# A transformer layer's output projections as seven half-size products per phase, with the first activations loaded from ScalarE's queue

## The chip, the core and the metric

The kernel runs on one core of a Trainium2 chip. The metric is the device time of one execution in microseconds (us), from the first to the last instruction and what lies around them. TensorE multiplies (PE in the profile, its weight loads PEld), VectorE (DVE), ScalarE (ACT) and GpSimd (POOL) work element by element, SyncE (SP) issues DMAs; ScalarE can issue them too. Each engine takes its instructions in order and waits on semaphores.

## The reference

One encoder layer over two sequences of 1024 and 512 tokens with 1024 features, in float32. The normed input is projected (`w_in`) for two branches, a bidirectional mLSTM and a grouped attention with rotary positions; what the change touches is behind them:

```python
y_m = (h_mem * sigmoid(o_m) * silu(z_m)) @ w_mo          # 1024 x 1024
y_a = (att * silu(z_a)) @ w_ao                           # 1024 x 1024
merged = sigmoid(g_m) * y_m + sigmoid(g_a) * y_a
out = rmsnorm(x + merged @ w_out, norm_final)            # for all 1536 tokens
```

## The kernel before, in words

Four stages follow each other, with a barrier between them: `project` (tiles named `a_`), `attend` (`t_`), `mlstm` (`m_`) and `finish` (`f_`). Only `finish` and its plan `finish_plan` change. When it begins, the gated outputs of the two branches, `g_mem` and `g_att` (features x tokens), and the gates sigmoid(g), in `p_feat`, lie in HBM.

TensorE multiplies in a format that keeps fewer bits than float32, so each operand is split: ScalarE copies it into `..._hi` (rounded), another engine subtracts that from the original into `..._lo`, and each product of 128 x 128 by 128 x 512 is three matmuls, hi x hi, hi x lo and lo x hi, summed in PSUM (`product`, lines 106 to 108).

`finish` has three phases. Phase 0 is `w_mo` by `g_mem`, phase 1 `w_ao` by `g_att`, both with features as rows of the result and 24 tiles of 128 x 512 (3 chunks of tokens, 2 halves of the weight's columns, 4 blocks). Phase 2 is the merged result by `w_out`, with 128 tokens as rows: 12 tiles of tokens by 2 halves of features. Each tile takes 8 steps of 128 along the inner dimension, 24 matmuls.

SyncE issues every load and store, in the order of `finish_plan` (a list sorted by ticks, of which only the order counts). A weight half of 512 columns comes in two loads of 1 MB into one buffer `raw` (L2026), each held until the one before has been split; activations come in pieces of 512 KB into two buffers (L2033). ScalarE makes the hi parts (L2102 weights, L2112 activations). GpSimd makes the lo parts (L2086 weights, L2091 activations), but VectorE those of the first activation chunk (L2125). VectorE takes each tile from PSUM, multiplying it by its gate (L2132 and L2139); the result of phase 0 is stored to `part` and loaded again in phase 1, where VectorE adds it (L2142). In phase 2 VectorE adds x to a tile (L2156), ScalarE squares and sums it (L2117), and a short chain to and fro (L2162 mean, L2119 root, L2165 reciprocal, L2167 scaling) ends in the store of 128 tokens.

Before `finish`, `project` already works by seven products of half size, with matmuls of 384 and of 256 columns; its sums and evacuations on VectorE are 768 or 1024 elements wide.

Of the kernel before, what the change touches and what calls it, by code (L numbers as in the profile page):

```python
# [4 lines left out]
F32 = mybir.dt.float32  # L5
# [1891 lines left out]
QBUFS = 3  # L1897
PHASES = 3
PER_PHASE = CB * 2 * NCH
QS = 2 * NCH  # L1900


def finish_plan():

    plan = []

    def at(tick, kind, *n):
        plan.append((tick, len(plan), kind, n))

    at(-5.0, "weights", 0, 0)  # L1910
    at(-4.9, "rows", 0, 0, 0)
    at(-4.8, "rows", 0, 0, 1)
    at(-4.7, "weights", 0, 1)
    at(-4.6, "rows", 0, 0, 2)
    at(-4.5, "rows", 0, 0, 3)
    at(-4.4, "weights", 1, 0)
    at(-1.0, "gate", 0)
    at(-0.5, "weights", 1, 1)
    at(0.0, "gate", 1)
    at(0.5, "gate", 2)  # L1920
    for i in range(ACT_PCS):
        at(1.0 + i, "rows", 0, 1, i)
        at(5.0 + i, "rows", 0, 2, i)
        at(9.0 + i // 2, "rows", 1, 0, i)
        at(13.0 + 2.1 * (i // 2), "rows", 1, 1, i)
        at(18.5 + 10.0 * (i // 2), "rows", 1, 2, i)
    for phase in (1, 2):
        end = PER_PHASE * phase
        for h, tick in enumerate((-10.0, -2.9)):
            at(end + tick, "weights", 2 * phase, h)  # L1930
        for h, tick in enumerate((-1.8, 1.2)):
            at(end + tick, "weights", 2 * phase + 1, h)
    for q in range(2 * QS):
        if q < QS:
            at(4 * q + 4.9, "store part", q)
        if q >= QBUFS:
            late = 0.0 if q < QS + QBUFS else 3.6
            at(4 * (q - QBUFS) + 6.2 + late, "gate", q)
    for m in range(PER_PHASE):
        at(PER_PHASE + m - 1.3, "add", m)  # L1940
    plan.sort()
    return plan


def finish(nc, x, p_feat, g_mem, g_att, w_mo, w_ao, w_out, norm_final, part, y):
# [6 lines left out]
    with Scope(nc, "f") as sc:  # L1952
        act_hi = sc.sb("act_hi", [P, KT, T], F32R)
        act_lo = sc.sb("act_lo", [P, KT, T], F32R)
        w_hi = sc.sb("w_hi", [P, 2, KT, UNIT], F32R)
        w_lo = sc.sb("w_lo", [P, 2, KT, UNIT], F32R)
        raw = sc.sb("raw", [P, KT // 2, UNIT])
        act_raw = [sc.sb(f"act_raw{b}", [P, 2, CH]) for b in range(2)]
        add = sc.sb("add", [P, 2, CH])
        stage = sc.sb("stage", [P, QBUFS, 4, CH])  # L1960
        stat = sc.sb("stat", [P, 2, 4])
        acc = [sc.pb(f"acc{b}", [P, CH]) for b in range(NB)]

        xt = [a[:].rearrange("p a b -> p (a b)") for a in act_raw]
        yt = [stage[:, 0, 2 * b:2 * b + 2, :].rearrange("p a b -> p (a b)") for b in range(2)]
        gain = add[:].rearrange("p a b -> p (a b)")

        raw_loaded = sc.sem("raw_loaded")
        w_hi_made, w_lo_made = sc.sem("w_hi_made"), sc.sem("w_lo_made")
        act_loaded = sc.sems("act_loaded", 2)  # L1970
        act_hi_made = sc.sem("act_hi_made")
        act_lo_made = sc.sems("act_lo_made", 2)
        acc_full = sc.sem("acc_full")
        evacuated = sc.sems("evacuated", NB)
        gate_loaded, part_stored = sc.sems("gate_loaded", QBUFS), sc.sems("part_stored", QBUFS)
        add_loaded, gated = sc.sems("add_loaded", 2), sc.sem("gated")
        x_loaded, gain_loaded = sc.sems("x_loaded", 2), sc.sem("gain_loaded")
        summed, squared, mean_made, root_made, rstd_made, normed = (sc.sem(n) for n in (
            "summed", "squared", "mean_made", "root_made", "rstd_made", "normed"))
        y_stored = sc.sems("y_stored", 2)  # L1980
        weights = (w_mo, w_ao, w_out)
        sources = (g_mem, g_att)

        firsts = [(c, slot, j) for c in range(NCH) for slot in range(2) for j in range(CB)]
        seconds = [(t, h) for h in range(2) for t in range(BLK)] + [(t, h) for t in range(BLK, TT) for h in range(2)]
        second_no = {th: 2 * PER_PHASE + n for n, th in enumerate(seconds)}


        def unit(n, ks=range(KT)):
            return [("w", n, 0, k) for k in ks]  # L1990

        def chunk(s, c, pieces=range(ACT_PCS)):
            return [("a", s, c, i) for i in pieces]

        lower, upper = range(KT // 2), range(KT // 2, KT)
        splits = (unit(0, lower) + chunk(0, 0, (0, 1)) + unit(0, upper) + chunk(0, 0, (2, 3)) + unit(1)
                  + chunk(0, 1) + chunk(0, 2) + chunk(1, 0) + chunk(1, 1) + unit(2) + unit(3) + chunk(1, 2)
                  + chunk(2, 0) + chunk(2, 1) + unit(4) + unit(5) + chunk(2, 2))

        def fview(ap):  # L2000
            return ap.rearrange("(b p) t -> p b t", p=P)

        def piece_no(s, c, i):
            return (s * NCH + c) * ACT_PCS + i
# [4 lines left out]
        def source(s, c, i):  # L2009

            if s < 2:
                return act_raw[piece_no(s, c, i) % 2][:]
# [243 lines left out]
```

## Time and profile before

| | us |
|---|---|
| device time, median of 3 runs (2481.43 to 2484.13) | 2481.69 |
| profiled execution, span from first to last instruction | 2479.4 |
| TensorE busy in the span | 2293.3 (92%) |
| VectorE busy | 1598.3 (64%) |
| ScalarE busy | 1221.5 (49%) |
| GpSimd busy | 1143.1 (46%) |
| first DMA of `finish` | at 2058.22 |

The profile lists no time of the profiled execution apart from its span. Busy time says how long an engine had an instruction in it; an instruction that has been issued and is held up by another engine counts as busy too. The granted clock is TensorE's, as a share of 2.4 GHz. A row of the order of time with "x4" is four instructions in a row, with their time together.

### The profile page before, as it was taken

The numbers are of one execution on the slowest core, as the hardware profiler recorded it, in microseconds if no ns is written. First come the engines' busy times: TensorE is split into PE (matmuls) and PEld (weight loads), VectorE is DVE, ScalarE is ACT, GpSimd is POOL, SyncE is SP. The second block draws the span as 40 slices with busy tenths as digits, with TensorE's granted clock in tenths as the row PEclk, the third lists the DMA queues.
The fourth block names the chain that finished last, engine by engine and source line by source line (L and its number), as shares of the span: only waits on it lengthen the run. The fifth ranks groups of instructions, "written<-read, shape, count | busy, mean of one in ns | idle before, by whom it ended". The sixth has DMA issues, their size and how long they took to land. (4 is left out here: it accounts for less than half of the span.)

```text
span 2479.4 us, 38165 instructions
## 1 busy us (share of the span) xinstructions
PE 2293.3 (92%) x14261; PEld 2105.2 (85%) x14261; DVE 1598.3 (64%) x2159; ACT 1221.5 (49%) x1956; POOL 1143.1 (46%) x626
## 2 busy tenths in 40 slices
PE   5999999999999999999969998989689995999998
PEld 5999999999999999999957777777578884888887
DVE  5566786767657667776548887888588872113222
ACT  4234653455533564345437887878578762220121
POOL 1455555545345545655437777777400003443420
PEclk9999999999999999999989999999899997999999
DMA  3334444465634444444352322321245525663332
GB/s 129 120 117 150 132 156 150 140 215 180 223 120 137 138 133 148 151 155 159 115 178 86 94 92 82 94 71 33 61 149 165 160 78 186 221 208 99 126 120 85
DMA packets 203457, 331.88 MB, mean 134 GB/s; under 512 B 10288, under 2 KB 96144, under 8 KB 203280
## 3 DMA queue, kind: packets, MB, share of 16 engines
q1 hardware_dynamic: 177712, 275.57, 34.2%
q10 hardware_dynamic: 25568, 54.01, 5.8%
q8 instruction: 104, 1.70, 0.3%
q14 instruction: 73, 0.60, 0.1%
HBM read 223.18 MB, written 106.37 MB: 133 GB/s over the span
## 5 line engine op out<-in xcount | busy, mean ns | idle before, releaser
L623 POOL TENSOR_TENSOR a_w_lo<-a_raw,a_w_hi 128x1024 fp32r<-128x1024 f32 (+1 forms) x152 | 394.3, 2595 | 321.6 <-ACT a_w_hi L960 321.4
L1082 PE MATMUL a_acc<-a_w_hi,a_act_hi 128*128 128x256 f32 (+1 forms) x1512 | 435.1, 288 | 11.2 <-DVE a_stage L794 8.5
L1083 PE MATMUL a_acc<-a_w_lo,a_act_hi 128*128 128x256 f32 (+1 forms) x1512 | 430.6, 285 | 0.0
L1084 PE MATMUL a_acc<-a_w_hi,a_act_lo 128*128 128x256 f32 (+1 forms) x1512 | 430.5, 285 | 0.0
L1082 PE MATMUL a_acc<-a_act_hi,a_w_hi 128*128 128x384 f32 x1120 | 381.7, 341 | 16.4 <-DVE a_stage L794 12.1
L1084 PE MATMUL a_acc<-a_act_hi,a_w_lo 128*128 128x384 f32 x1120 | 376.0, 336 | 0.0
L1083 PE MATMUL a_acc<-a_act_lo,a_w_hi 128*128 128x384 f32 x1120 | 375.8, 336 | 0.0
L1783 POOL TENSOR_TENSOR t_prob<-t_prob,t_rsum 128x1024 f32<-128x1024 f32 (+1 forms) x192 | 308.2, 1609 | 126.0 <-DVE t_rsum L1803 126.0
L960 ACT ACTIVATE a_w_hi<-a_raw 128x1024 fp32r<-128x1024 f32 (+1 forms) x190 | 201.4, 1060 | 330.8 <-PE a_acc L1084 324.0
L1082 PEld LDWEIGHTS a_acc<-a_w_hi,a_act_hi 128*128 128x128 f32 x1512 | 292.3, 193 | 13.1 <-issue 9.6
L1083 PEld LDWEIGHTS a_acc<-a_w_lo,a_act_hi 128*128 128x128 f32 x1512 | 292.2, 193 | 0.0
L1084 PEld LDWEIGHTS a_acc<-a_w_hi,a_act_lo 128*128 128x128 f32 x1512 | 292.1, 193 | 0.0
L794 DVE TENSOR_TENSOR a_stage<-a_parts,a_acc 128x768 f32<-128x768 f32 (+2 forms) x152 | 144.2, 948 | 164.1 <-PE a_acc L1084 163.8
L1082 PEld LDWEIGHTS a_acc<-a_act_hi,a_w_hi 128*128 128x128 f32 x1120 | 211.4, 189 | 20.8 <-issue 15.9
L2086 POOL TENSOR_TENSOR f_w_lo<-f_raw,f_w_hi 128x512 fp32r<-128x512 f32 x48 | 63.7, 1357 | 354.1 <-ACT f_w_hi L2102 354.1
L1799 DVE TENSOR_REDUCE t_nmax<-t_scr 128x1 f32<-128x1024 f32 (+1 forms) x192 | 199.4, 1039 | 35.7 <-PE t_scr L1862 35.5
L1809 DVE TENSOR_TENSOR t_pt_lo<-t_flip,t_pt_hi 128x512 fp32r<-128x512 f32 x320 | 206.9, 680 | 18.3 <-issue 10.3
L1862 PE MATMUL t_scr<-t_k,t_q 128*128 128x512 f32 x640 | 185.8, 406 | 29.7 <-DMA t_k<-stacks 19.5
L1830 ACT ACTIVATE t_prob<-t_scr,t_nmax 128x1024 f32<-128x1024 f32 (+1 forms) x192 | 187.5, 977 | 49.1 <-DVE t_nmax L1799 33.5
L1083 PEld LDWEIGHTS a_acc<-a_act_lo,a_w_hi 128*128 128x128 f32 x1120 | 211.5, 189 | 0.0
L1084 PEld LDWEIGHTS a_acc<-a_act_hi,a_w_lo 128*128 128x128 f32 x1120 | 211.2, 189 | 0.0
L1871 PE MATMUL t_flip<-t_ident,t_prob 128*128 128x128 f32 x1280 | 183.6, 277 | 25.5 <-DVE t_pt_lo L1809 25.3
(217 smaller groups left out, 5045.5 us busy)
## 6 DMA issues: line engine op xcount, KB each, us to landing
a_raw<-w_in SPq DMA_DIRECT2D x56, 1024.0 KB, 5.3
p_feat<-a_stage ACTq DMA_DIRECT2D x40, 768.0 KB, 4.3
stacks<-a_guest SPq DMA_DIRECT2D x72, 256.0 KB, 2.7
a_raw<-w_in SPq DMA_DIRECT2D x32, 512.0 KB, 4.7
p_tok<-a_stage ACTq DMA_DIRECT2D x20, 768.0 KB, 3.6
t_q<-stacks SPq DMA_DIRECT2D x8, 1536.0 KB, 6.5
t_k<-stacks SPq DMA_DIRECT2D x16, 768.0 KB, 8.9
m_raw<-p_feat SPq DMA_DIRECT2D x24, 512.0 KB, 4.0
```

The source lines that it names most:

```text
L623: nc.gpsimd.tensor_sub(slot_of(w_lo, r, b), weights_of(r, b), slot_of(w_hi, r, b).bitcast(F32))\
L794: ins = nc.vector.tensor_add(out, known[:, :, skip:], a[:, :, skip:])
L960: nc.scalar.activation(slot_of(w_hi, r, b), weights_of(r, b), ACT.Copy).then_inc(hi_made, 1)
L1082: nc.tensor.matmul(out, s_hi, m_hi, start=begin, stop=False)
L1083: nc.tensor.matmul(out, s_hi, m_lo, start=False, stop=False)
L1084: last = nc.tensor.matmul(out, s_lo, m_hi, start=False, stop=end)
L1783: nc.gpsimd.tensor_mul(prob[n % 3][:, 0:w], prob[n % 3][:, 0:w], rsum[:, 1, n % 4:n % 4 + 1].to_broadcast([P, w])).then_inc(normed, 1)
L1799: nc.vector.tensor_reduce(out=nmax[:, n % 4:n % 4 + 1], in_=scr[n % 2][:, 0:w], axis=AX.X, op=ALU.max, negate=True).then_inc(max_made, 1)
L1809: nc.vector.tensor_sub(pt_lo[b][place(m, i)], flip[x % FLIPS][:], pt_hi[b][place(m, i)].bitcast(F32)).then_inc(lo_made[x % FLIPS], 1)
L1830: nc.scalar.activation(prob[n % 3][:, 0:w], scr[n % 2][:, 0:w], ACT.Exp, bias=nmax[:, n % 4:n % 4 + 1], accum_out=rsum[:, 0, n % 4:n % 4 + ...
L1862: ins = nc.tensor.matmul(scr[n % 2][:, i * CH:(i + 1) * CH], q_t[s][:, hd % 2, q * P:(q + 1) * P], k_t[s][:, part, keys], start=(part == 0 ...
L1871: ins = nc.tensor.transpose(flip[x % FLIPS][:, j, :], prob[n % 3][:, (4 * i + j) * P:(4 * i + j + 1) * P], ident[:])
```

## The change

Each phase's product is split along all three dimensions in halves. With the blocks of the activations a11, a12, a21, a22 (token half, inner half; 512 x 768 each) and of the weights b11, b12, b21, b22 (inner half, feature half; 512 x 512), seven products of half the size replace eight: F11 = a11 b11, F12 = a12 b21, F7 = (a11 - a21)(b22 - b12), F6, F5, F3 and F4 with further sums. VectorE makes the sums of activations in place ("a sum"), GpSimd those of weights ("b sum"). ScalarE makes all hi parts, GpSimd all lo parts of weights, VectorE all lo parts of activations. Operands lie in two sets of buffers, used in turn. All results of a phase are combined in two buffers `first` and `second`: ScalarE copies F11 from PSUM, and VectorE adds the others from PSUM, once or twice for each tile (`EVACUATIONS`). In phases 0 and 1 a product is 4 tiles of 128 x 768 with two halves of 384 columns; in phase 2 it is 6 tiles of 128 tokens x 512.

Phase 0 is now attention's (`w_ao`, `g_att`), phase 1 the mLSTM's. GpSimd multiplies by the gates ("gate"), 16 tiles of 128 x 768 a phase; VectorE adds the stored tiles of phase 0 to those of phase 1 ("merge"). Three quarters of the merged result go directly into the operand buffers of phase 2, one quarter through HBM. In phase 2 GpSimd adds x ("add rows", "add x"), and VectorE and ScalarE do the norm per tile of tokens.

Each engine has its own list of steps, sorted by ticks of one product. The loads of phase 0 are issued at once: the weights by SyncE, the first block in four pieces of 128 rows, and the activations by ScalarE, the first block in four pieces too, ahead of its first activation. In the first product the inner dimension is the outer loop. The diff, cut to what is spoken of:

```diff
+HT2 = T // 2
+HB = CH
+KB = KT // 2
+MT, ROWT = HB // P, HT2 // P
+PRODS = 7
+NPHASE = 3
+F11, F12, F7, F6, F5, F3, F4 = range(PRODS)
+BLOCKS = (F12, F5, F3, F4)
+EVACUATIONS = (0, 1, 1, 2, 2, 1, 1)
+A_ROLE = {F11: "a11", F12: "a12", F7: "a21", F6: "a21", F5: "a11", F3: "a21", F4: "a22"}
+B_ROLE = {F11: "b11", F12: "b21", F7: "b12", F6: "b12", F5: "b11", F3: "b22", F4: "b12"}
+A_SUMS, B_SUMS = (F7, F6, F5, F3), (F7, F6, F5, F4)
...
+        for j in range(PRODS):
+            g = base + j
+            for k in range(KB):
+                ready = g - (0.6 if g == PRODS * 2 else 0.93) + 0.1 * k
+                at("act", ready, "b high", g, k)
+                at("act", ready + 0.01, "a high", g, k)
+                at("pool", ready + 0.06, "b low", g, k)
+                at("dve", ready + 0.06, "a low", g, k)
+                if j in A_SUMS:
+                    at("dve", g - 1.38 + 0.09 * k, "a sum", g, k)
+                if j in B_SUMS:
+                    at("pool", g - 1.45 + 0.09 * k, "b sum", g, k)
+            for m in range(count):
+                done = g + (m + 1) / count
+                at("pe", g + m / count, "product", g, m)
+                if j == F11:
+                    at("act", done + 0.02, "copy", phase, m)
+                else:
+                    at("dve", done + 0.02, "evacuate", g, m)
+                if j == F12 and last:
+                    at("pool", done + 0.3, "add rows", m)
+                if j in BLOCKS and not last:
+                    n = BLOCKS.index(j) * MT + m
+                    late = 0.08
+                    at("pool", done + late, "gate", phase, n)
+                    if phase == 0:
+                        at("sp", done + 0.25, "store part", n)
+                    else:
+                        at("dve", done + 0.2, "merge", n)
+                        if j == BLOCKS[0]:
+                            at("sp", done + 0.3, "store merged", n)
+        if not last:
+            for n in range(len(BLOCKS) * MT):
+                use = base + BLOCKS[n // MT] + (n % MT + 1) / MT
+                at("sp", use - 0.75 if phase else use - 0.9, "load gate", phase, n)
+                if phase:
+                    at("sp", use - 0.5, "load part", n)
...
+    at("sp", -3.0, "load first")
+    for i, role in enumerate(("b21", "b12", "b22")):
+        at("sp", -2.0 + 0.1 * i, "load b", 0, role)
...
+        end = PRODS * phase
+        for tick, what, role in ((-1.6, "b", "b11"), (-1.5, "a", "a11"), (-1.45, "a", "a12"), (-1.3, "b", "b21"),
+                                 (-0.9, "a", "a21"), (-0.85, "b", "b22"), (0.02, "b", "b12"), (0.05, "a", "a22")):
+            if what == "b" or phase == 1:
+                at("sp", end + tick, f"load {what}", phase, role)
+    at("sp", PRODS * 2 - 1.35, "load merged")
+    base = PRODS * 2
+    at("sp", base + 0.6, "load rows")
+    for n in range(3 * ROWT):
+        if n < ROWT:
+            use = base + F6 + (n + 1) / ROWT + 0.15
+        else:
+            use = base + F5 + ((n - ROWT) // 2 + 1) / ROWT + 0.2 + 0.05 * (n % 2)
+        at("sp", use - 0.9, "load x", n)
+        at("pool", use, "add x", n)
+    at("sp", base + 4.9, "load gain")
+    for t in range(TT):
+        half, m = divmod(t, ROWT)
+        done = base + (F3 if half == 0 else F4) + (m + 1) / ROWT
+        at("act", done + 0.04, "square", t, 1)
+        at("act", done + 0.05, "square", t, 0)
+        at("dve", done + 0.12, "mean", t)
+        at("act", done + 0.13, "root", t)
+        at("dve", done + 0.14, "normalise", t)
+        at("sp", done + 0.2, "store y", t)
...
+                    if kind == "load first":
+                        for k in range(KB):
+                            sp.dma_start(b_raw[0][:, k, :], b_source(0, "b11")[:, k, :]).then_inc(b_head[k], 16)
...
+                    elif kind == "b low":
+                        g, k = n
+                        pool.wait_ge(b_hi_made, splits_made(g, k))
+                        nc.gpsimd.tensor_sub(b_lo[g % 2][:, k, :], b_rawk(g, k), b_hi[g % 2][:, k, :].bitcast(F32)).then_inc(b_lo_made, 1)
+                    elif kind == "gate":
+                        phase, i = n
+                        j, m = BLOCKS[i // MT], i % MT
+                        s = gate_slot(phase, i)
+                        pool.wait_ge(gate_loaded[s], gate_loads(phase, i))
+                        pool.wait_ge(evacuated, evacuations(PRODS * phase + j, m))
+                        src = {F12: piece(second, 0, m), F5: a_raw[a_place(0, "a11")][:, m, :],
+                               F3: piece(first, 0, m), F4: piece(second, 0, m)}[j]
+                        nc.gpsimd.tensor_mul(cut(s), cut(s), src).then_inc(gated, 1)
...
+                for k in range(KB):
+                    act.dma_start(a_raw[0][:, k, :], a_source(0, "a11")[:, k, :]).then_inc(a_head[k], 16)
+                for role in ("a12", "a21", "a22"):
+                    s = a_place(0, role)
+                    act.dma_start(a_raw[s][:], a_source(0, role)).then_inc(a_loaded[s], 16)
...
+                    elif kind == "a low":
+                        g, k = n
+                        dve.wait_ge(a_hi_made, splits_made(g, k))
+                        nc.vector.tensor_sub(a_lo[g % 2][:, k, :], a_rawk(g, k), a_hi[g % 2][:, k, :].bitcast(F32)).then_inc(a_lo_made, 1)
+                    elif kind == "evacuate":
+                        g, m = n
+                        phase, j = divmod(g, PRODS)
+                        dve.wait_ge(multiplied, tiles_done(g, m))
+                        one, two = (halves(piece(b, phase, m), phase) for b in (first, second))
+                        if j == F12:
+                            dve.wait_ge(copied, copies_made(phase, m))
+                            if phase:
+                                dve.wait_ge(gated, gates_made(phase - 1, 3 * MT + old_tile(phase, m)))
+                            nc.vector.tensor_add(two, one, bank(phase, m)).then_inc(evacuated, 1)
...
+                        elif j == F6:
+                            dve.wait_ge(evacuated, evacuations(g - 1, m))
+                            nc.vector.tensor_add(two, two, bank(phase, m)).then_inc(evacuated, 1)
+                            nc.vector.tensor_add(one, one, bank(phase, m)).then_inc(evacuated, 1)
...
+                        nc.vector.tensor_add(out, cut(s), cut(part_slot(i))).then_inc(merged, 1)
...
+                    elif kind == "normalise":
+                        t = n[0]
+                        dve.wait_ge(root_made, CREDIT + t + 1)
+                        nc.vector.reciprocal(stat[:, t, 4:5], stat[:, t, 3:4]).then_inc(rstd_made, 1)
+                        dve.wait_ge(rstd_made, CREDIT + t + 1)
+                        for h in range(2):
+                            out = out_piece(t, h)
+                            nc.vector.scalar_tensor_tensor(out=out, in0=out, scalar=stat[:, t, 4:5], in1=gain[:, h * CH:(h + 1) * CH],
+                                                           op0=ALU.mult, op1=ALU.mult).then_inc(normed, 1)
...
+                def triple(out, stat_hi, stat_lo, mov_hi, mov_lo, start, stop):
+                    nc.tensor.matmul(out, stat_hi, mov_hi, start=start, stop=False)
+                    nc.tensor.matmul(out, stat_hi, mov_lo, start=False, stop=False)
+                    return nc.tensor.matmul(out, stat_lo, mov_hi, start=False, stop=stop)
...
+                def feature_step(g, m, k, h):
+                    b, o, t = g % 2, slice(m * P, (m + 1) * P), slice(h * HT2 // 2, (h + 1) * HT2 // 2)
+                    return triple(acc[m][:, h, 0:HT2 // 2], b_hi[b][:, k, o], b_lo[b][:, k, o], a_hi[b][:, k, t], a_lo[b][:, k, t],
+                                  k == 0, k == KB - 1)
+
+                for k in range(KB):
+                    await_operands(0, k)
+                    for m in range(MT):
+                        for h in range(2):
+                            ins = feature_step(0, m, k, h)
+                        if k == KB - 1:
+                            ins.then_inc(multiplied, 1)
+                for _, _, kind, n in plan["pe"]:
+                    g, m = n
+                    if g == 0:
+                        continue
+                    phase = g // PRODS
+                    await_bank(g, m)
+                    for k in range(KB):
+                        if m == 0:
+                            await_operands(g, k)
+                        if phase < 2:
+                            for h in range(2):
+                                ins = feature_step(g, m, k, h)
+                        else:
+                            b, o = g % 2, slice(m * P, (m + 1) * P)
+                            ins = triple(bank(phase, m), a_hi[b][:, k, o], a_lo[b][:, k, o], b_hi[b][:, k, :], b_lo[b][:, k, :],
+                                         k == 0, k == KB - 1)
+                    ins.then_inc(multiplied, 1)
```

## Rows read from the trace of the kernel before

**Rows 1.** Order of time, start of `finish`: start us, us, engine, line, operation, tiles.

```profile
2058.22 0.37 SPq L2026 DMA_DIRECT2D f_raw<-w_mo  x1
2063.36 2.19 ACT L2102 ACTIVATE f_w_hi<-f_raw 128x512 fp32r<-128x512 f32 x4 [11.98 <-DMA f_raw<-w_mo]
2064.07 5.93 POOL L2086 TENSOR_TENSOR f_w_lo<-f_raw,f_w_hi 128x512 fp32r<-128x512 f32 x4 [275.03 <-ACT f_w_hi L2102]
...
2066.53 4.56 DVE L2125 TENSOR_TENSOR f_act_lo<-f_act_raw,f_act_hi 128x1024 fp32r<-128x1024 f32 x2 [17.86 <-ACT f_act_hi L2112]
2069.02 0.76 PE L106 MATMUL f_acc<-f_act_hi,f_w_hi 128*128 128x512 f32 x1 [18.27 <-DVE f_act_lo L2125]
...
2073.85 0.50 PE L108 MATMUL f_acc<-f_act_hi,f_w_lo 128*128 128x512 f32 x1
```

**Rows 2.** Order of time, end of `finish`.

```profile
2471.42 0.39 PE L108 MATMUL f_acc<-f_w_hi,f_act_lo 128*128 128x512 f32 x1
2471.85 0.69 DVE L2156 TENSOR_TENSOR f_stage<-f_act_raw,f_acc 128x512 f32<-128x512 f32 x1 [4.66 <-PE f_acc L108]
2472.61 1.06 ACT L2117 ACTIVATE f_act_raw<-f_stage 128x1024 f32<-128x1024 f32 x1 [9.31 <-DVEq L2160]
...
2474.41 1.29 DVE L2167 SCALAR_TENSOR_TENSOR f_stage<-f_stage,f_stat,f_add 128x1024 f32<-128x1024 f32 x1
2475.73 0.34 SPq L2076 DMA_DIRECT2D y<-f_stage  x1
```

**Rows 3.** Busy time by stretch of `finish`, with granted clock, DMA share and GB/s.

```profile
core 0: us, PE busy (x) PEld busy (x) DVE busy (x) ACT busy (x) POOL busy (x), PEclk, DMA share, GB/s
...
2075.00:2100.00 25.00, 18.97 (x77) 15.60 (x78) 6.62 (x5) 8.19 (x14) 12.18 (x9) 0.86 0.56 201
2100.00:2150.00 50.00, 50.00 (x222) 41.40 (x221) 6.19 (x9) 13.03 (x13) 31.28 (x16) 1.00 0.72 230
...
2300.00:2350.00 50.00, 50.00 (x222) 41.39 (x222) 14.63 (x16) 8.32 (x14) 25.14 (x16) 1.00 0.31 100
```

**Rows 4.** What TensorE waited for, 2040 to 2480: us in total, times, longest.

```profile
PE f_acc L106 <- DVE f_act_lo L2125: 25.0, 2, 18.3
```

**Rows 5.** Order of time, TensorE at 512 columns and full clock, 42 matmuls apart.

```profile
2089.03 0.39 PE L107 MATMUL f_acc<-f_act_lo,f_w_hi 128*128 128x512 f32 x1
...
2098.55 0.39 PE L107 MATMUL f_acc<-f_act_lo,f_w_hi 128*128 128x512 f32 x1
```

**Rows 6.** Order of time, TensorE in `project` at 384 columns, 12 matmuls apart.

```profile
380.00 0.33 PE L1082 MATMUL a_acc<-a_act_hi,a_w_hi 128*128 128x384 f32 x1
...
382.07 0.33 PE L1082 MATMUL a_acc<-a_act_hi,a_w_hi 128*128 128x384 f32 x1
```

**Rows 7.** Busy time by short stretches of the start, columns as in rows 3.

```profile
2072.00:2074.00 2.00, 2.00 (x6) 1.36 (x5) 0.00 (x0) 0.00 (x0) 0.00 (x0) 0.50 1.03 387
2074.00:2076.00 2.00, 0.35 (x2) 0.00 (x0) 0.00 (x0) 0.63 (x2) 0.00 (x0) 0.98 1.06 407
...
2078.00:2080.00 2.00, 0.00 (x0) 0.00 (x0) 1.46 (x1) 1.45 (x2) 2.00 (x3) 0.50 0.00 0
```

**Rows 8.** Order of time, VectorE's additions with two operands in SBUF.

```profile
2244.23 1.89 DVE L2142 TENSOR_TENSOR f_stage<-f_stage,f_add 128x512 f32<-128x512 f32 x1
...
2249.67 0.69 DVE L2142 TENSOR_TENSOR f_stage<-f_stage,f_add 128x512 f32<-128x512 f32 x1
...
2260.55 2.78 DVE L2142 TENSOR_TENSOR f_stage<-f_stage,f_add 128x512 f32<-128x512 f32 x1
```

**Rows 9.** Order of time, GpSimd's low parts.

```profile
2098.79 5.04 POOL L2086 TENSOR_TENSOR f_w_lo<-f_raw,f_w_hi 128x512 fp32r<-128x512 f32 x4 [5.79 <-ACT f_w_hi L2102]
...
2240.82 4.75 POOL L2091 TENSOR_TENSOR f_act_lo<-f_act_raw,f_act_hi 128x1024 fp32r<-128x1024 f32 x2 [3.20 <-ACT f_act_hi L2112]
2255.45 10.14 POOL L2091 TENSOR_TENSOR f_act_lo<-f_stage,f_act_hi 128x1024 fp32r<-128x1024 f32 x4 [9.88 <-ACT f_act_hi L2112]
```

**Rows 10.** Groups of VectorE by shape: busy us, mean ns, idle before.

```profile
L794 DVE TENSOR_TENSOR a_stage<-a_parts,a_acc 128x768 f32<-128x768 f32 x144 | 136.6, 949 | 158.7 <-PE a_acc L1084 158.4
...
L2139 DVE TENSOR_TENSOR f_stage<-f_stage,f_acc 128x512 f32<-128x512 f32 x24 | 16.5, 688 | 87.3 <-PE f_acc L108 87.3
```

More of the change, by code:

```diff
@@ L1964, in finish @@
[L1964 to L1993, printed above, removed]
@@ new lines, in finish @@
+        a_lo = [sc.sb(f"a_lo{i}", [P, KB, HT2], F32R) for i in range(2)]
+        b_hi = [sc.sb(f"b_hi{i}", [P, KB, HB], F32R) for i in range(2)]
+        b_lo = [sc.sb(f"b_lo{i}", [P, KB, HB], F32R) for i in range(2)]
+        first, second = sc.sb("first", [P, MT * HT2]), sc.sb("second", [P, MT * HT2])
+        tile = sc.sb("tile", [P, NTILE * HT2])
+        stat = sc.sb("stat", [P, TT, 5])
+        acc = [sc.pb(f"acc{i}", [P, 2, CH]) for i in range(MT)]
+        a_head, b_head = sc.sems("a_head", KB), sc.sems("b_head", KB)
@@ new lines, in finish, with a_place, a_rawk, b_rawk @@
+        gate_row = (R_GM + D, R_GM)
+        part_view = part.rearrange("(h m p) t -> h m p t", h=2, p=P)
+        def a_place(phase, role):
+            return A_PLACES[phase][role]
+        def a_rawk(g, k):
+            return a_raw[a_place(g // PRODS, A_ROLE[g % PRODS])][:, k, :]
+        def b_rawk(g, k):
+            return b_raw[B_PLACES[B_ROLE[g % PRODS]]][:, k, :]
+        def sums_made(js, g, k):
+            return CREDIT + (sum(j in js for j in range(g % PRODS)) + g // PRODS * len(js)) * KB + k + 1
@@ new lines, in stores_of, with cut, part_slot, piece @@
+        def stores_of(slot):
+            return CREDIT + 16 * sum(q % NTILE == slot for q in range(len(BLOCKS) * MT))
+        def cut(s):
+            return tile[:, s * HT2:(s + 1) * HT2]
+        def part_slot(n):
+            return GATES + n % (NTILE - GATES)
+        def piece(buffer, phase, m):
+            n = HT2 if phase < NPHASE - 1 else CH
+            return buffer[:, m * n:(m + 1) * n]
+        def halves(ap, phase):
+            return ap.rearrange("p (h t) -> p h t", h=2) if phase < NPHASE - 1 else ap
@@ new lines, in bank, with out_piece @@
+        def bank(phase, m):
+            return acc[m][:, :, 0:HT2 // 2] if phase < NPHASE - 1 else acc[m // 2][:, m % 2, :]
+        def out_piece(t, h):
+            half, m = divmod(t, ROWT)
+            if half == 0:
+                return piece(tile if h == 0 else first, 2, m)
+            return piece(second, 2, m) if h == 0 else piece(y22, 2, m)
+        y22 = a_raw[a_place(2, "a11")][:].rearrange("p a b -> p (a b)")
+        spare = a_raw[a_place(2, "a12")][:].rearrange("p a b -> p (a b)")
@@ new lines, in finish, with x_piece, a_source @@
+        gain, junk = spare[:, 0:D], [spare[:, D + CH * h:D + CH * (h + 1)] for h in range(2)]
+        x_cut = [tile[:, (GATES + i) * HT2:(GATES + i) * HT2 + CH] for i in range(3)]
+        def x_piece(n):
+            if n < ROWT:
+                return n, 1, first, evacuations(2 * PRODS + F6, n)
+            m, other = divmod(n - ROWT, 2)
+            return ROWT + m, 0 if other else 1, second if other else y22, evacuations(2 * PRODS + F5, m)
+        def a_source(phase, role):
+            t, k = A_PART[role]
+            return sources[phase][k * HB:(k + 1) * HB, t * HT2:(t + 1) * HT2].rearrange("(k p) t -> p k t", p=P)
```

550 lines of the change are left out of this document (326 added, 224 removed).

## The prediction

> **What bounds the kernel now.** I read the start and the end of the last stage in order of time, then the busy rows by stretch, then what TensorE waits for. The stage's first DMA is issued at 2058.22 us of a span of 2479.4, the first matmul starts at 2069.02, the last at 2471.42 [rows 1, 2]. From 2100 on TensorE is busy without a gap at full clock, while VectorE and GpSimd are each far from full [rows 3]. In the whole stage it waits 25.0 us, 18.3 of them before its first matmul and 6.7 in one stop soon after [rows 1, 4]. So the last stage is bound by the columns that TensorE streams, plus a start and an end that nothing covers.
>
> **TensorE's work.** Before: 3 phases x 24 tiles x 24 matmuls = 1728 of 512 columns. From the first of two rows to the second are 42 of them: 9.52 / 42 = 0.2267 us each [rows 5], in all 391.7. After: in phases 0 and 1 a product is 4 tiles x 4 steps x 2 halves x 3 = 96 matmuls of 384 columns. The first stage has that shape, 12 in 2.07 us, 0.1725 each [rows 6]: 16.56 us a product, 115.9 a phase. In phase 2 a product is 6 x 4 x 3 = 72 of 512: 16.32, a phase 114.3. Sum 346.1, which is 45.6 us less.
>
> The Trainium skill (TensorE: Matmul & The Clock Gate, section "Wait — 56ns, not 53.3ns?") has back-to-back matmuls start every N / 2.4 GHz plus 2.5 ns. That would make 162.5 and 215.8 ns, by estimate 327 us in all; the rows have 172.5 and 226.7, and the rows stand.
>
> **The start.** One queue alone already moved 387 GB/s at a DMA share of 1.03 [rows 7], so a second queue adds no rate; what changes is that small pieces come first and that no load is held behind a split. A weight load of 1 MB was usable 5.14 us after its issue [rows 1]: 2.6 at 400 GB/s and 2.5 fixed. The first pair of pieces (0.26 + 0.39 MB, 1.6 us) is there at 2058.5 + 2.5 + 1.6 = 2062.6. ScalarE issues seven DMAs before its first split, at about 0.37 us each by the row of SyncE's [rows 1]: 2.6 us, over by 2060.8, hidden by the transfer. Then come two splits on ScalarE (2.19 / 4 = 0.55 for 512 [rows 1]; I take 0.78 for 768) and GpSimd's and VectorE's subtractions one after the other (below): first matmul at about 2065.3, 3.7 us earlier. Bounds: 2062.6, and 2069 if the splits come no sooner than now. TensorE ran its first matmuls at half clock, 12 in about 5.1 us instead of 2.7 [rows 1]; I keep that loss of 2.4 once. The second stop of now (6.7 us, in which the clock falls from 0.98 to 0.50 [rows 7]) goes.
>
> Without any later wait TensorE would end at 2065.3 + 2.4 + 346.1 = 2413.8.
>
> **What takes its place.** The new stage gives VectorE and GpSimd far more to do, and the two exclude each other whenever VectorE reads two operands from SBUF. Such an addition of 512 takes VectorE 0.69 us while GpSimd rests. Issued at 2244.23 it took 1.89, to 2246.12; GpSimd's instructions had ended at 2245.57, 0.55 earlier. Issued at 2260.55, in the middle of GpSimd's work, it took 2.78, and GpSimd's four instructions took 10.14 instead of twice 4.75 [rows 8, 9]. At the start VectorE's second subtraction of 1024 ends at 2071.09, 1.09 after GpSimd's last at 2070.00 [rows 1]. So one waits until the other's instruction is over, in both directions. VectorE's evacuations from PSUM don't: 24 of them average 0.688 [rows 10]. The time for which an instruction holds this common path: GpSimd 1.26 for 512 (5.04 / 4) and 2.375 for 1024 (4.75 / 2) [rows 9], so 1.82 for 768 by the middle; VectorE 0.55 for 512 and 1.09 for 1024, so 0.82 for 768.
>
> Counted from the diff, per phase: GpSimd 28 low parts of weights and 16 weight sums (512 each), 16 gates (768) in phases 0 and 1, 24 additions of x (512) in phase 2. VectorE 28 low parts and 16 sums of activations (768), and 16 merges (768) in phase 1.
> Phase 0: 44 x 1.26 + 16 x 1.82 + 44 x 0.82 = 55.4 + 29.1 + 36.1 = 120.6.
> Phase 1: 120.6 + 16 x 0.82 = 133.7.
> Phase 2: 68 x 1.26 + 36.1 = 121.8.
> Each is over TensorE's 115.9, 115.9 and 114.3. VectorE alone has 67 to 80 us a phase with its evacuations (0.95 for 768, 0.69 for 512 [rows 10]), GpSimd 85, so no engine is full by itself: the common path is. Bounds: TensorE's sum, if the queues' lead absorbed all of it, and from the other side the path with idle gaps (both in the rivals).
>
> This work can't start freely. GpSimd's third job is the weight sums of product F7, which need the last of 10.5 MB: 2058.5 + 2.5 + 10.5 / 0.4 = 2087.2. The low parts of the first two products (16.6 us) and F7's activation sums (3.3) are over by then. What must pass before the last product's low parts are ready is 100.7 + 133.7 + 119.3 (phase 2 less two additions of x that come behind) = 353.7, so they are ready at 2441 at the earliest. Product F6 has the least of it, 4 x 1.26 + 8 x 0.82 = 11.6 against 16.6 us of TensorE; I let the path stand idle for those 5 us once, in phase 0, where there is little backlog: 2446. Bounds of the idle time: none, as in the 7 us of the start in which it changed hands without a gap [rows 1], and a tenth, 35 us.
>
> Behind that, TensorE has 5 tiles of 2.72 us and one triple left, 14.3: it ends at 2460. The 46 us above 2413.8 are its waits for low parts.
>
> Not counted: banks (TensorE needs one again 3/4 of a product, 12 us, after filling it) and transfers (some 66 MB in 400 us, on engines that give 0.4 MB per us; in the list of TensorE's waits no DMA stands [rows 4]). SyncE's queue is in order, and a load behind a wait for a merge is late by as much as the merges are; loads have half a product (8 us) of lead for that, and if it is used up, the cost is that of the second rival.
>
> **The end.** Now 7.6 us from the end of the last matmul (2471.8) to 2479.4. The chain of one token tile runs from 2471.85 to 2475.70 [rows 2]; with the square halved (1.06 to about 0.6) it is 3.4. Its steps go to and fro between VectorE and ScalarE, in order, so a tile occupies VectorE's queue for 3.45 us while TensorE brings one every 2.72: five times 0.73 is 3.7 late, then 3.45, then the store as now (3.7): 10.8. Bounds 7 and 13.
>
> **Sum:** 2460 + 10.8 = 2471 us of span, 8.4 less than now. The median of the runs lies 2.3 above the span; the profiled execution has no time listed beyond its span, so I put the same 2.3 on top: 2473.
>
> The Trainium skill (SBUF — State Buffer, section "Who interferes with whom") says that the shared pair is taken for the whole instruction and the loser blocks fully. The rows agree on the blocking; if the hold were the full 0.95 of a lone VectorE instruction and not 0.82, 148 such instructions would by estimate add 19 us, and the change would lose.
>
> **Rivals.**
> TensorE stays the bound: the lead that splits have (about half a product) swallows the excess. For it: phase 0 is only 5 us over. Against: phases 1 and 2 are 18 and 7.5 over, and a lead is used up once. From 2413.8 + 10.8 + 2.3 = 2427, with up to 28 us of waits 2455. Chance 0.15.
>
> Slower: the path idles at each product. VectorE's queue is in order: low parts of the next product stand behind evacuations and merges, which wait for TensorE's tile, GpSimd's gate and a loaded part. While its head waits, GpSimd may have nothing ready, and TensorE then waits for the low part. For it: the three wait for each other, and a stop of several us costs clock too [rows 7]. Against: the same lead. With no idle time the span is 2466; 13 us over the 19 products from F7 on, 0.7 each, give all back, and from 1.0 each the kernel is slower. At 1.6 each, 30 us: 2498. Chance 0.25 for 2487 and up.
>
> In between, the same time (2477 to 2487): 0.15.
>
> The start does not do what it says: the first matmul at 2069 and F7's operands no sooner than said. It costs at most 4 us, inside the forecast.
>
> **Numbers.** Within 0.2% (5 us) is what a measurement of this kernel can't tell from no change. Forecast (2455 to 2477): 0.45. Faster 0.45 + 0.15 = 0.60, same 0.15, slower 0.25. Range 2438 to 2497: it leaves out about 0.08 below and 0.11 above.
>
> **What would show it.** The first matmul near 2065; in phases 1 and 2 TensorE's waits ahead of a product put down to VectorE's and GpSimd's low parts, some 46 us in all; VectorE's two-operand instructions of 768 averaging well over 0.95 us, its PSUM ones not; GpSimd busy above three quarters of the stage. Wrong, if TensorE runs without gaps from 2100 on (first rival), if its waits exceed 60 us (second), or if DMAs head the list of its waits after F7.

## The result, and the profile after

The changed kernel takes 2507.49 us (median of 4 runs, 2505.44 to 2508.45), beside 2481.56 for the kernel before (4 runs, 2480.61 to 2484.13): a ratio of 1.0104, 95% interval 1.009 to 1.0118. It is slower by 26 us, where 2473 was forecast. The profiled execution has a span of 2506.3, against 2470.6 in the forecast before rounding.

In order of time, the start of the last stage (answers to [rows 1]):

```profile
2058.14 2.08 SPq L2137 DMA_DIRECT2D f_b_raw<-w_ao  x4
2058.15 2.33 ACTq L2298 DMA_DIRECT2D f_a_raw<-g_att  x4
2060.26 4.18 SPq L2165 DMA_DIRECT2D f_b_raw<-w_ao  x3
2060.51 4.13 ACTq L2301 DMA_DIRECT2D f_a_raw<-g_att  x3
...
2064.69 0.63 ACT L2312 ACTIVATE f_b_hi<-f_b_raw 128x512 fp32r<-128x512 f32 x1 [15.11 <-issue]
...
2067.53 0.69 PE L2459 MATMUL f_acc<-f_a_hi,f_b_hi 128*128 128x384 f32 x1 [18.59 <-DVE f_a_lo L2391]
```

The first matmul starts 9.39 us after the first DMA, before 10.80. ScalarE's first split waits for no data but for its own queue ("issue"): seven DMAs took it 6.5 us to issue.

Busy time by stretch, columns as in [rows 3]:

```profile
2200.00:2225.00 25.00, 25.00 (x146) 25.00 (x145) 22.52 (x13) 11.23 (x16) 25.00 (x13) 1.00 0.90 343
...
2350.00:2375.00 25.00, 25.00 (x112) 20.69 (x111) 25.00 (x18) 7.63 (x12) 25.00 (x13) 1.00 0.28 95
2375.00:2400.00 25.00, 19.76 (x81) 15.58 (x80) 21.46 (x19) 5.97 (x9) 25.00 (x15) 0.93 0.00 0
...
2450.00:2475.00 25.00, 15.90 (x50) 11.36 (x51) 12.30 (x22) 10.39 (x26) 6.99 (x6) 0.66 0.27 99
2475.00:2507.00 32.00, 5.63 (x24) 3.98 (x22) 18.52 (x39) 11.86 (x40) 0.00 (x0) 0.66 0.37 137
```

From 2350 to 2375 VectorE (third) and GpSimd (fifth) both stand at 25.00 of 25 us, with 18 and 13 instructions: a busy row that holds much standing. In the last two stretches TensorE is at 15.90 and 5.63, and no other engine is full.

What TensorE waited for, from 2040 to 2520 (us in total, times, longest; answers to [rows 4]):

```profile
PE f_acc L2459 <- DVE f_a_lo L2391: 30.5, 6, 18.6
PE f_acc L2459 <- POOL f_b_lo L2271: 20.3, 11, 3.1
...
PE f_acc L2459 <- DVE f_first L2424: 4.0, 2, 3.0
PE f_acc L2459 <- DVE f_second L2407: 3.0, 1, 3.0
```

Groups by shape from 2050 to 2507 (busy us, mean ns, idle before; the last row answers to [rows 10]):

```profile
L2271 POOL TENSOR_TENSOR f_b_lo<-f_b_raw,f_b_hi 128x512 fp32r<-128x512 f32 x84 | 147.2, 1772 | 298.7 <-ACT f_b_hi L2312 298.7
L2391 DVE TENSOR_TENSOR f_a_lo<-f_a_raw,f_a_hi 128x768 fp32r<-128x768 f32 x84 | 135.8, 1644 | 56.1 <-ACT f_a_hi L2326 56.0
...
L2440 DVE TENSOR_TENSOR f_a_raw<-f_tile 128x768 f32<-128x768 f32 x12 | 18.7, 1557 | 19.3 <-POOL f_tile L2280 19.3
...
L2421 DVE TENSOR_TENSOR f_first<-f_first,f_acc 128x768 f32<-128x768 f32 x8 | 7.5, 944 | 0.0
```

VectorE's low parts of 768 average 1644 ns, its additions with one operand in PSUM 944.

The end in order of time (answers to [rows 2]):

```profile
2448.22 0.38 SPq L2222 DMA_DIRECT2D f_a_raw<-norm_final  x1
...
2453.02 0.63 ACT L2347 ACTIVATE f_a_raw<-f_first 128x512 f32<-128x512 f32 x1 [14.03 <-DMA f_a_raw<-norm_final]
...
2454.78 0.83 ACT L2326 ACTIVATE f_a_hi<-f_a_raw 128x768 fp32r<-128x768 f32 x1
...
2458.02 1.75 DVE L2453 SCALAR_TENSOR_TENSOR f_first<-f_first,f_stat,f_a_raw 128x512 f32<-128x512 f32 x1
2459.70 0.95 DVE L2391 TENSOR_TENSOR f_a_lo<-f_a_raw,f_a_hi 128x768 fp32r<-128x768 f32 x1
...
2460.70 0.80 PE L2459 MATMUL f_acc<-f_b_hi,f_a_hi 128*128 128x512 f32 x1 [5.95 <-DVE f_a_lo L2391]
...
2481.29 0.39 PE L2461 MATMUL f_acc<-f_b_hi,f_a_lo 128*128 128x512 f32 x1
...
2482.03 0.68 DVE L2429 TENSOR_TENSOR f_second<-f_second,f_acc 128x512 f32<-128x512 f32 x1
...
2485.51 0.68 DVE L2429 TENSOR_TENSOR f_second<-f_second,f_acc 128x512 f32<-128x512 f32 x1
...
2503.04 0.33 SPq L2227 DMA_DIRECT2D y<-f_a_raw  x1
```

ScalarE stands 14.03 us in front of a square that waits for the norm's gain (it writes its unused result beside it, in the same freed buffer), and SyncE had issued that load only at 2448.22, behind the last loads of x, each of which waits for a GpSimd addition to free its buffer. In ScalarE's queue the high parts of the last product's steps stand behind that square; the high part at 2454.78 has its low part at 2459.70, behind two normalisations on VectorE, and TensorE gets it at 2460.70. When TensorE is done, VectorE is still busy with the first half of the tokens; the second half's six tiles then follow 3.48 us apart. Some 4 of the 14.5 us that the last product loses are clock, not waiting: with a granted clock of 0.66 from 2450 to 2475, its first 19 matmuls take about 0.43 us each instead of 0.227.

For all kernels below I took the same five numbers from the trace, which add up to the span: start of the first matmul, 346.1 us of streaming (forecast), what TensorE lost before the first matmul of the last product (waits, and columns at half clock), what it lost in the last product, and the tail from the end of the last matmul. In us:

| | first matmul | lost before last product | lost in last product | tail | span |
|---|---|---|---|---|---|
| forecast | 2065.3 | 48.4 | 0 | 10.8 | 2470.6 |
| changed kernel | 2067.5 | 53.4 | 14.5 | 24.8 | 2506.3 |
| e1_gain_early | 2067.0 | 52.6 | 7.7 | 21.3 | 2494.7 |
| e2_norm_apart | 2067.8 | 52.9 | 10.3 | 12.4 | 2489.5 |
| e7_gain_norm | 2069.0 | 52.5 | 7.8 | 9.0 | 2484.5 |
| e3_psum_low | 2068.2 | 42.0 | 9.9 | 24.7 | 2490.9 |
| e4_one_queue | 2064.2 | 53.1 | 15.3 | 24.8 | 2503.5 |
| e8_dve_low | 2065.7 | 37.0 | 17.6 | 24.7 | 2491.1 |
| e9_all_low | 2061.1 | 37.5 | 1.4 | 15.7 | 2461.8 |
| e10_half_low | 2065.8 | 53.4 | 6.4 | 9.0 | 2480.7 |
| e11_merge_late | 2065.7 | 45.0 | 13.1 | 24.7 | 2494.6 |
| e12_all_merge | 2066.3 | 30.0 | 1.4 | 15.7 | 2459.5 |

The forecast's row puts all of its waits before the last product. By its own sum the low parts of that product's first step were ready at 2439.7 and those of its last at 2446, so some 4 us of the 48.4 belong into the product.

The stage's first DMA moves by some us from run to run (2055.4 to 2060.1 in these), which the first column carries. Each row is one execution: that of e10 is 4.9 us over the median of its runs, that of e8 3.2 under it, the others lie within 2.2. Each kernel's ratio is to runs of the kernel before made with it (medians 2479.48 to 2481.56). Its interval is 2 to 4 us wide to either side, so a difference of two ratios is known to within some 5 us.

### The profile page after: what moved, and what is told of

It is laid out like the page before. It is cut to its first block and busy times, and to the rows that moved or that the text cites. A ratio compares the mean times of both kernels' runs of the same rounds, so it can differ in the third digit from the quotient of the medians.

```text
span 2506.3 us, 39118 instructions
## 1 busy us (share of the span) xinstructions
PE 2268.4 (91%) x14381; PEld 2116.9 (84%) x14381; DVE 1833.3 (73%) x2331; ACT 1283.8 (51%) x2078; POOL 1339.5 (53%) x734
## 5 line engine op out<-in xcount | busy, mean ns | idle before, releaser
L2271 POOL TENSOR_TENSOR f_b_lo<-f_b_raw,f_b_hi 128x512 fp32r<-128x512 f32 x84 | 147.2, 1772 | 298.7 <-ACT f_b_hi L2312 298.7
L1082 PEld LDWEIGHTS a_acc<-a_w_hi,a_act_hi 128*128 128x128 f32 x1512 | 292.1, 193 | 13.1 <-issue 9.5
L1082 PEld LDWEIGHTS a_acc<-a_act_hi,a_w_hi 128*128 128x128 f32 x1120 | 211.2, 189 | 20.6 <-issue 15.7
L623 POOL TENSOR_TENSOR a_w_lo<-a_rest,a_w_hi 128x1024 fp32r<-128x1024 f32 (+1 forms) x38 | 103.9, 2734 | 223.5 <-ACT a_w_hi L960 223.5
```

The lines of the kernel that those rows point to most:

```text
L623: nc.gpsimd.tensor_sub(slot_of(w_lo, r, b), weights_of(r, b), slot_of(w_hi, r, b).bitcast(F32))\
L1082: nc.tensor.matmul(out, s_hi, m_hi, start=begin, stop=False)
L2271: nc.gpsimd.tensor_sub(b_lo[g % 2][:, k, :], b_rawk(g, k), b_hi[g % 2][:, k, :].bitcast(F32)).then_inc(b_lo_made, 1)
```

## The experiments

My theory after reading the trace: the changed kernel loses in two places. The end is longer because the norm stands in order in VectorE's and ScalarE's queues with the last product's splits; and TensorE starves behind the path that VectorE and GpSimd share. Rivals: the end is only the last of a delay that the path has made, or the transfers and queues do it.

**The gain loaded earlier (e1).** One tick in the written order:

```diff
-    at("sp", base + 4.9, "load gain")
+    at("sp", base + 3.5, "load gain")
```

> The load of the norm's gain is put earlier in SyncE's order (tick 3.5 of the last phase instead of 4.9); nothing else changes. Theory A (VectorE's and GpSimd's common path sets the time up to the last product, and the norm's chain after it, which starts with the gain): ScalarE's 14 us wait for the gain goes, the low parts of the last product's steps 2 and 3 come some 10 us sooner, the chain starts some 12 us sooner: about 2495 us. Rival B (the chain's start is set by GpSimd's additions of x, the gain is late only because they are): under 4 us, 2503 or more.

Measured 2498.09, ratio 1.0077 [1.006, 1.0094]; the last product loses 7.7 instead of 14.5. One small load, late by its place in SyncE's queue alone, costs 6.7 us, to some 5 (1.0104 less 1.0077, of 2480); the profiled spans differ by 11.6.

**The norm's steps a tile apart (e2).** VectorE takes a tile's mean one tile later than before and scales the tile one later still, so that it doesn't turn to a tile whose answer from ScalarE is still under way:

```diff
-        at("dve", done + 0.12, "mean", t)
-        at("act", done + 0.13, "root", t)
-        at("dve", done + 0.14, "normalise", t)
-        at("sp", done + 0.2, "store y", t)
+        at("dve", done + 0.025 + 1 / ROWT, "mean", t)
+        at("act", done + 0.03 + 1 / ROWT, "root", t)
+        at("dve", done + 0.03 + 2 / ROWT, "normalise", t)
+        at("sp", done + 0.05 + 2 / ROWT, "store y", t)
```

> Only the order of the norm's steps changes: VectorE takes the mean of a tile behind the evacuation of the next one, and scales it behind the one after that. Theory A: VectorE stands in its queue waiting for ScalarE in each tile (4.1 us a tile in the first half, 3.5 in the second, against about 2.8 of work), so 12 tiles give back 10 to 13 us: about 2496 us, and TensorE's last matmul is at most 5 us earlier. Rival B (the last product and the stores set the end): no change, within 3 us of 2507.

Measured 2492.0, ratio 1.0052 [1.0035, 1.0069], 4 us better than expected; the tail falls from 24.8 to 12.4.

**Both (e7).** 

> The earlier gain load and the norm's steps set apart, together. Theory A (two separate faults of the end: the chain starts late, and VectorE waits in it): the gains of 9 and 15 us add up but for the part that both shorten, the last product's own delay: 20 to 24 us, 2484 to 2488 us, still not under the 2479.5 of the kernel before, because the 50 us that TensorE waits ahead of the last product stay. Rival B (both shorten the same wait): 2490 or more.

Measured 2487.8, ratio 1.0036 [1.0023, 1.0049]. The end is worth 16.9 us (1.0104 less 1.0036), less than the 20 to 24 expected, and the tail is now 9.0, inside the bounds forecast; but the kernel is still slower than before, so the end is not all.

**A low part that doesn't take the path (e3).** In phase 2 VectorE's low parts subtract a bank of PSUM in place of the high part: the same instruction in width and place, with one operand out of PSUM. Its results aren't the layer's.

```diff
+                        if g > 2 * PRODS:
+                            nc.vector.tensor_sub(halves(a_lo[g % 2][:, k, :], 0), halves(a_rawk(g, k), 0), acc[3][:, :, 0:HT2 // 2])\
+                                .then_inc(a_lo_made, 1)
```

> In the last phase, from its second product on, VectorE's low parts of activations subtract what lies in an unused PSUM buffer in place of the high part, so the last phase's result is not the layer's; the 24 instructions keep their place, length and waits, but read one operand from SBUF only. Theory A (two-operand VectorE instructions and GpSimd's exclude each other): each of them drops to 0.95 us without waiting, 24 x 0.82 = 20 us leave the common path, and TensorE's waits of the last phase behind its first product (8.6 in F6, 3.0 in F3, part of 14.5 in F4) shrink by 10 to 14 us: about 2495 us. Rival B (the waits come from the order of the queues and from round trips): under 4 us.

Measured 2494.24, ratio 1.006 [1.0043, 1.0077]. Groups by shape of this run, its 60 untouched and its 24 changed low parts:

```profile
L2395 DVE TENSOR_TENSOR f_a_lo<-f_a_raw,f_a_hi 128x768 fp32r<-128x768 f32 x60 | 101.2, 1717 | 45.1 <-ACT f_a_hi L2326 45.1
...
L2392 DVE TENSOR_TENSOR f_a_lo<-f_a_raw,f_acc 128x768 fp32r<-128x768 f32 x24 | 22.2, 945 | 2.0 <-ACT f_a_hi L2326 2.0
```

1717 ns with two operands in SBUF, 945 with one (the same 24 average 1508 in the changed kernel); and TensorE's losses of 8.6 us at phase 2's fourth product and 3.0 at its sixth are 0.0 each. What it waits for GpSimd's low parts falls too, from 20.3 to 11.3:

```profile
PE f_acc L2463 <- POOL f_b_lo L2271: 11.3, 9, 3.1
```

GpSimd's own work is the same as before, so it isn't that work by itself that holds TensorE here. The Trainium skill (SBUF — State Buffer, section "Who interferes with whom") has a VectorE instruction with at most one SBUF input, outside the modes that use both ports, keep off the pair of ports shared with GpSimd; the rows agree. The shared path does starve TensorE, as the prediction had it.

**One queue at the start (e4).** SyncE issues the first activations, each piece behind its weights; ScalarE issues none.

```diff
                             sp.dma_start(b_raw[0][:, k, :], b_source(0, "b11")[:, k, :]).then_inc(b_head[k], 16)
+                            sp.dma_start(a_raw[0][:, k, :], a_source(0, "a11")[:, k, :]).then_inc(a_head[k], 16)
```

> The first phase's activations are issued by SyncE between the weights; ScalarE issues no DMA in the last stage. Theory A (the start is set by bytes, one queue moves them as fast): F7 starts within 2 us of 2103, the first matmul at 2067 to 2069, the time within 3 us of 2507. Rival B (the second queue carries the start): F7 5 us or more later and the time 2512 or more.

Measured 2505.13, ratio 1.0104 [1.0087, 1.0121]: no difference that the interval can show. The first matmul, expected at 2067 to 2069, missed to the good side: 5.86 us after the first DMA against 9.39, and F7, expected within 2 us of 2103, started at 2100.0. In order of time:

```profile
2058.35 0.34 SPq L2138 DMA_DIRECT2D f_b_raw<-w_ao  x1
2058.74 0.42 SPq L2139 DMA_DIRECT2D f_a_raw<-g_att  x1
...
2061.33 0.63 ACT L2309 ACTIVATE f_b_hi<-f_b_raw 128x512 fp32r<-128x512 f32 x1 [11.54 <-DMA f_b_raw<-w_ao]
...
2064.21 0.69 PE L2456 MATMUL f_acc<-f_a_hi,f_b_hi 128*128 128x384 f32 x1 [15.04 <-DVE f_a_lo L2388]
```

The split at 2061.33 waits for its data, 3 us after the issue; in the changed kernel the same split waited until 2064.69 for ScalarE's own issuing. The Trainium skill (Trainium Kernel Development and Optimization, section "Key Constraints") says that issuing from several engines only saves issue time; here the second queue cost 3.5 us of start, since the engine that issues is the one that splits. In the seven traces with two queues the first matmul comes 8.6 to 9.4 us after the first DMA, in the four with one 5.7 to 6.8.

**All low parts on VectorE (e8).** By [rows 8, 9] GpSimd holds the path 1.26 us for 512 elements and VectorE 0.55, so the weights' low parts move from GpSimd to VectorE, with a semaphore of their own (`DVE_STEPS` holds all four steps of a product):

```diff
-                at("pool", ready + 0.06, "b low", g, k)
+                at("dve" if k in DVE_STEPS else "pool", ready + 0.055, "b low", g, k)
```

> VectorE makes the low parts of the weights too, with a semaphore of its own; the norm and the start are as in the changed kernel. Theory A (the common path is the bound): an instruction of 512 holds it 0.55 us from VectorE and 1.26 from GpSimd, 28 of them a phase: 20 us less path per phase, so phases need 101, 114 and 102 against TensorE's 116, 116 and 114. TensorE's waits ahead of the last product go from 50 to under 25 us, the time to about 2480. Rival B (VectorE's in-order queue is the bound: it gets 15 us more a phase, near 95 to 100 with its evacuations): the waits stay or grow, all on VectorE, 2505 or more.

Measured 2496.11, ratio 1.0068 [1.0052, 1.0083], 16 us over what was expected. The part about the path held: 37.0 us are lost before the last product instead of 53.4. Groups by shape of this run:

```profile
L2404 DVE TENSOR_TENSOR f_a_lo<-f_a_raw,f_a_hi 128x768 fp32r<-128x768 f32 x84 | 113.5, 1351 | 11.8 <-ACT f_a_hi L2335 11.7
L2400 DVE TENSOR_TENSOR f_b_lo<-f_b_raw,f_b_hi 128x512 fp32r<-128x512 f32 x84 | 77.3, 920 | 25.3 <-ACT f_b_hi L2321 25.3
```

A low part of 512 takes VectorE 920 ns, GpSimd took 1772. But the end stood: what came earlier waited for the gain (14.2 us in front of the same square), and the last product lost 17.6. One bottleneck hides the other: by the ratios the moved low parts are worth 8.9 us with the old end (1.0104 less 1.0068) and, with the start of e4, 23.1 with the repaired one (1.0036 less 0.9943, e9 below).

**All four together (e9), and with half of the low parts (e10).** e9 is e7, e4 and e8 in one; e10 moves only steps 1 and 3 of each product to VectorE.

> All that helped at once: gain early, norm apart, activations on SyncE's queue, all low parts on VectorE. Theory A: 2507 less 22 (end), 2.5 (start) and 25 (path): about 2458 us, faster than both kernels. Rival B (VectorE's queue becomes the bound): 2475 to 2490, between the two.

> As the kernel with all that helped, but VectorE makes the low parts of the weights for two of the four steps, GpSimd for the others: 10 us less path per phase (111, 124 and 112). Theory A: phase 1 stays over TensorE's time by 8 us, so 5 to 12 us slower than with all four on VectorE, about 2468. Rival B (VectorE's queue): faster than with all four.

e9: 2464.98, ratio 0.9943 [0.993, 0.9957], faster than both kernels, but 7 us over theory A: the path gave back 15.9 us of the 25 expected, and the tail, 9.0 in e7, is 15.7. TensorE now ends 29 us earlier than in e7, and VectorE, with no wait left in the tail, finishes a tile every 2.24 us.

e10: 2477.63, ratio 0.9992 [0.9983, 1.0001], 10 us over the 2468 expected and, by the ratios, 12.2 behind e9, at the upper edge of theory A's 5 to 12; rival B, faster than e9, is out. Against e7, e10 is 10.9 us faster and e9 23.1, both with the start of e4: half of the low parts bring about half, as a path that adds up holds would have it. Busy time from 2375 to 2450, columns as above; e9 and then e10:

```profile
2375.00:2450.00 75.00, 68.89 (x302) 56.08 (x300) 73.93 (x107) 30.90 (x72) 50.61 (x26) 0.99 0.32 108
```

```profile
2375.00:2450.00 75.00, 66.77 (x276) 53.42 (x275) 74.17 (x76) 25.55 (x44) 64.74 (x37) 0.95 0.21 64
```

VectorE is as full in e10 with 76 instructions as in e9 with 107; its low parts of 512 average 1346 ns there and 940 in e9, so more of its time is standing behind GpSimd. In this trace e10 loses 53.4 us before the last product, as much as e7 with no low part moved, against the medians above; it is the longest of e10's 11 executions, and where it lost more than the others isn't known.

**The merges later (e11, e12).** VectorE's merges of y and its gate wait in VectorE's queue for GpSimd, 27.2 us in 12 waits in the changed kernel (19.3 in the row of L2440 above, 7.9 in its other form). They move by a quarter of a product, alone (e11) and on top of e9 (e12):

```diff
-                        at("dve", done + 0.2, "merge", n)
+                        at("dve", done + 0.45, "merge", n)
...
-                            at("sp", done + 0.3, "store merged", n)
+                            at("sp", done + 0.55, "store merged", n)
```

> The changed kernel with one thing moved: VectorE's merges of y and its gate, and the store of y behind them, stand 0.25 of a product later in the written order, so that GpSimd's gate multiplication is done when VectorE comes to them. In the changed kernel VectorE stands about 27 us in front of these merges. Theory A (a merge that waits for its gate holds the low parts queued behind it, and so TensorE's next product): the waits ahead of the second phase's third, sixth and seventh products and of the third phase's first, 6.0, 5.7, 7.5 and 7.9 us, lose some 10 us in all, the time is 2495 to 2502. Rival B (GpSimd and VectorE together have no time left on the SBUF port they share, so that the idle time in front of the merges is GpSimd's time anyway): 2504 to 2510, with the idle time of VectorE in front of other instructions in its place.

> The version with the early gain load, the norm's steps one tile apart, one queue at the start and all the weights' low parts on VectorE (2464.98), with the merges 0.25 of a product later as well. Theory A (the merges waiting for their gates are what is left of the waits in the second phase, 25.9 us in 10 waits of VectorE's low parts): 2453 to 2460. Rival B (VectorE's own work is the bound there): 2462 to 2468, within the interval of the version without it.

e11: 2498.49, ratio 1.0075 [1.006, 1.0091]. e12: 2459.52, ratio 0.9913 [0.9899, 0.9926], the fastest of all. What VectorE waited for, e11 and then e12:

```profile
DVE f_a_raw L2440 <- POOL f_tile L2280: 6.2, 4, 2.2
DVE f_tile L2440 <- POOL f_tile L2280: 4.9, 2, 3.1
```

```profile
DVE f_a_raw L2450 <- POOL f_tile L2291: 1.9, 2, 0.9
```

Of the 27.2 us 11.1 are left in e11, and TensorE loses 8.4 us less before the last product: a wait at the head of an in-order queue costs what stands behind it. Theory A in both, in e12 at the upper edge of its range. Busy time of e12 where TensorE still loses:

```profile
2100.00:2150.00 50.00, 47.13 (x261) 46.49 (x260) 50.00 (x49) 16.29 (x24) 22.28 (x11) 0.97 0.20 72
...
2319.00:2345.00 26.00, 22.45 (x75) 16.91 (x76) 26.00 (x23) 11.61 (x19) 14.61 (x7) 0.74 0.50 188
```

VectorE (third) has 50.00 of 50 and 26.00 of 26 us, while GpSimd (fifth) is at 22.28 and 14.61. That points to VectorE's own queue as the bound where TensorE still loses time; no run tested it by taking work off VectorE and off the shared path too (e10 put two of four low parts back on GpSimd, and was slower than e9).

## Why the prediction was wrong

The changed kernel's span is 35.7 us over the forecast: 2.2 at the start, 5.0 before the last product, 14.5 in it and 14.0 behind it (second row of the table less the first). So 28.5 lie at the end (24.5, if the forecast's own 4 are counted into the last product), and **the step that failed is "The end"**.

- **The end** (forecast 10.8 behind the last matmul, nothing before it). I followed one tile's chain and reckoned the second half's six tiles as if VectorE were free when TensorE fills them. Left out: the first half's six tiles go through the same chain, finished by the product F3, so their steps stand among the splits and evacuations of the last product; and the gain, whose load stands behind 18 loads of x in SyncE's queue. The pitch of 3.48 us per tile (3.45 forecast) was right, but six of them follow the last matmul instead of what is left of five times 0.73. e1, e2 and e7 show it: 6.7, 12.9 and together 16.9 us, by the ratios, each to some 5 us. The half clock, too, was charged once, at the start, and not behind the stops of the last product (some 4 us). Not all of the 28.5: in e7 the last product still loses 7.8, while in e9, with the low parts on VectorE too, it loses 1.4; that rest belongs to the path.
- **The path's idle time** (forecast 5 us). From the two engines' instructions in order of time between 2087.2 and 2450, leaving out VectorE's that read PSUM, the path was free for 21.7. The holds were a little short: 341 us against 347.5 forecast to that point (353.7 less three steps' low parts); the 19 us more that the prediction estimated for a hold of the full 0.95 didn't come. 16.7 us more idle and 6.4 less held made the last product's first step some 10 us late (11 by the table: 2.2, 5.0 and the 4 that the forecast's row puts before that product). This is the second rival's mechanism, in the place that it named: e11 takes 8.4 of the loss away by moving the merges alone. 21.7 us are 1.1 for each of the 19 products, over the 1.0 from which that rival had the kernel slower and under the 1.6 of its own time. The end would have turned the sign by itself (8.4 us were forecast as gain), and what e7 has left without it does so too: 13.9 us over the forecast's span, of them 3.7 at the start, 4.1 before the last product and 7.8 in it.
- **The path itself** was right: both engines at 25.00 of 25, GpSimd busy for 75.4% of the stage (over three quarters forecast), TensorE's waits put down mostly to L2391 and L2271, 1644 ns against 944, and e3 and e8, which relieve it in two ways. All its waits behind the first matmul are 39 us, where some 46 were named; the rest of what TensorE loses is columns at half clock.
- **The start** (first matmul at 2065.3, from a first DMA at 2058.5): 9.4 us instead of 6.8. I took 0.37 us for each of ScalarE's seven issues from a row of SyncE [rows 1]; the four small took 0.58 each, the three large 1.38, and they weren't hidden. With one queue it is 5.9.
- **TensorE's work** was right: the product F12 of phase 0 starts at 2086.36 and F7 at 2103.00, 16.64 for 96 matmuls, where 16.56 was forecast. Products of phase 2 without waits take 16.32, as forecast.
- **"No DMA heads the waits"**: right for TensorE's list. The gain was a DMA that held ScalarE's queue, one engine further from the view that I read.

## What to carry to other kernels

When work moves to helper engines, write out the last product by queue: what stands, in order, in front of its last operands, the parameter loads too, and let no engine's queue hold two steps of one chain next to each other (e2: 12.9 us). Where VectorE and GpSimd share a path, count each operation by how long it holds it, and put it on the engine that holds it for less, even when that engine is the busier (e8: 16.4 us less lost before the last product, of which 8.9 show in the time). A wait at the head of an in-order queue is to be placed late enough that it isn't one (e11: 8.4 us less).

## What I had not expected of the hardware

- Issuing the first seven DMAs held ScalarE's queue for 6.5 us (2.33 for four of 0.4 MB, 4.13 for three of 1.6 MB); SyncE's at the same time took 2.08 for four and 4.18 for three. With all on SyncE (e4) each of the eight small ones took 0.34 to 0.60.
- On the path that they share, a low part of 512 takes VectorE 920 ns (e8), while GpSimd needed 1772. GpSimd's other instructions got no shorter by it: its multiplications of `f_second` by a gate average 2221 ns in e8 and 2284 in the changed kernel, its additions of x to `f_first` 2578 and 2088.
- A relieved path stands free longer: from 2087.2 to the last product's first matmul 18.7 us in e7, 46.9 in e9 with all low parts moved. Of the 51 us less that it was held 28 came back as idle time (that e9's stage began 4.6 us earlier is part of it); e12's further 7.4 us, by the ratios, come from order alone.
